# A diagonal-block inversion stage: pieces ordered by one list, and solved 16 x 16 blocks brought back dense

## The edit

The nested walk over pairs and steps gives way to one list, `LEVELS`, of single pieces for single chunks, which PE, DVE and ACT each follow. Semaphore counts are looked up from a piece's place in the list. The last merge's second product goes to bank 4 instead of the bank of the pair, and its `n1` half is kept in `inv` instead of `n1[x]`. The convolution of head 7 now stands ahead of that of head 6, each with its `silu`; the counts that they wait for are unchanged (`conv_silu(act, j)` waits for `conv_done` of j + 2, and each convolution adds 1). The solved blocks of 4 chunks come back in one transfer into `compact` (128 partitions x 16 units x 16 values), and a product with the mask `block_mask` writes `invT[c]` as a whole: on VectorE for chunks 0 and 1, on GpSimd for the rest. The zeroing of `invT` is gone. Cut to its core:

```diff
         cut = sb("cut", [P, 8])
+        block_mask = sb("block_mask", [P, BASES])
...
+        compact = r.take(BATCH * H4, BASE)
...
-        RECUR = [[(0, "ks")], [(0, "vn")], [(0, "ds")], [(1, "ks")], [(1, "vn")], [(1, "ds")], []]
-        PREPARE = {(0, 4): 0, (0, 5): 1, (0, 6): 2, (1, 0): 3, (1, 1): 4, (1, 4): 5, (2, 1): 6, (2, 4): 7}
...
+        LEVELS = [("turn", 0), ("cut", 0), ("n0", 0), ("turn", 1), ("n0", 1), ("cut", 1), ("conv", 7), ("silu", 7),
+                  ("x0", 0), ("x0", 1), ("n1", 0), ("conv", 6), ("n1", 1), ("x1", 1), ("x1", 0), ("silu", 6),
+                  ("tr", 1), ("tr", 0), ("turn", 3), ("solve", 0), ("b", 0), ("n2", 1), ("n0", 3), ("turn", 2),
+                  ("n2", 0), ("solve", 1), ("x0", 3), ("cut", 2), ("n0", 2), ("ks", 0), ("x2", 0), ("cut", 3),
+                  ("n1", 3), ("solve", 2), ("x0", 2), ("vn", 0), ("x1", 3), ("ds", 0), ("n1", 2), ("solve", 3),
+                  ("b", 1), ("ks", 1), ("x1", 2), ("cut", 4), ("tr", 3), ("x2", 1), ("b", 2), ("n2", 3), ("tr", 2),
+                  ("vn", 1), ("cut", 5), ("x2", 3), ("turn", 4), ("n2", 2), ("ds", 1), ("cut", 6), ("turn", 5),
+                  ("b", 3), ("x2", 2), ("ks", 2), ("turn", 7), ("n0", 5), ("turn", 6), ("n0", 4), ("x0", 5),
+                  ("b", 4), ("x0", 4), ("vn", 2), ("sel", 0), ("n1", 5), ("ds", 2), ("n1", 4), ("x1", 5), ("x1", 4),
+                  ("sel", 1), ("tr", 5), ("ks", 3), ("qd", 0), ("tr", 4), ("n0", 7), ("sel", 2), ("n2", 5),
+                  ("n0", 6), ("vn", 3), ("x0", 7), ("n2", 4), ("ds", 3), ("x2", 4), ("x0", 6), ("ks", 4), ("n1", 7),
+                  ("x2", 5), ("sel", 3), ("n1", 6), ("vn", 4), ("b", 5), ("x1", 7), ("ds", 4), ("b", 6), ("x1", 6),
+                  ("sel", 4), ("ks", 5), ("tr", 7), ("b", 7), ("n2", 7), ("tr", 6), ("vn", 5), ("n2", 6), ("x2", 7),
+                  ("ds", 5), ("x2", 6)]
...
+        def nth(kinds, kind, c):
+            return [at for at in LEVELS if at[0] in kinds].index((kind, c)) + 1
+        def n_product(kind, c):
+            return nth(("n0", "n1", "n2"), kind, c)
...
+        SOLVE_ROWS = ((1, 6), (6, 10), (10, 13), (13, BASE))
...
+        def last_block(x):
+            return heads(bank(4))[0:HALF_P, :, x * HALF_P:(x + 1) * HALF_P]
...
+        def full_inverse(eng, c):
+            shape = [P, H4, BASES, BASE]
+            u = H4 * (c % BATCH)
+            return eng.tensor_tensor(invT[c].rearrange("p (h b q) -> p h b q", h=H4, b=BASES),
+                                     compact[:, u:u + H4, :].unsqueeze(2).broadcast_to(shape),
+                                     block_mask[:, :].unsqueeze(1).unsqueeze(3).broadcast_to(shape), ALU.mult)
         def delta_dve(dve, step):
...
+            def level(kind, c):
+                x = c % 2
+                if kind == "turn":
+                    if c < 2:
+                        dve.wait_ge(inv_in, 16)
+                        step(full_inverse(dve, c))
+                    else:
+                        dve.wait_ge(inv_full, c - 1)
+                    if c in (2, 3):
+                        dve.wait_ge(raw_done, QU + 1)
+                    if c >= 4:
+                        dve.wait_ge(d_dx, n_second("x2", c - 4))
                     dve.transpose(inv[c % 4], invT[c]).then_inc(d_invx, 1)
...
+                elif kind == "x2":
+                    dve.wait_ge(d_dx, n_second(kind, c))
+                    dve.tensor_scalar(blocks(invT[c], 0, HALF_P, HALF_P), last_block(x), -1.0, None, ALU.mult
+                                      ).then_inc(d_inv, 1)
+                elif kind == "conv":
+                    conv_dve(dve, step, c)
+                elif kind == "solve":
+                    low_dve(dve, step, 1, *SOLVE_ROWS[c])
+                elif kind == "sel":
+                    selected_dve(dve, step, c)
+                elif kind == "qd":
                     queries_dve(dve, step)
...
+                elif kind == "b":
+                    pre_dve(dve, step, c, "b")
+                elif kind in ("ks", "vn", "ds"):
+                    rec(c, kind)
...
-            delta_pairs(pre, step_x, rec)
+            for kind, c in LEVELS:
+                level(kind, c)
...
+            def level(kind, c):
+                x = c % 2
+                if kind in ("n0", "n1"):
+                    act.wait_ge(d_n1, n_product(kind, c))
+                    act.activation(n1[x], bank(2 * x), ACT.Copy).then_inc(d_n1s, 1)
...
+                elif kind == "n2":
+                    act.wait_ge(d_n1, n_product(kind, c))
+                    act.activation(top(inv[c % 4])[HALF_P:P, :, :], top(bank(2 * x + 1))[HALF_P:P, :, :], ACT.Copy
+                                   ).then_inc(d_n1s, 1)
...
         def delta_pool(pool, step):
             low_pool(pool, step, 0)
-            pool.wait_ge(key_ready, 2)
-            pool.memset(inv_pairs[0], 0.0).then_inc(inv_zero, 1)
             pool.wait_ge(l2_done, 1)
             pool.wait_ge(d_exp, NBATCH)
             pool.tensor_copy(attnT, upper[:, OWN, :]).then_inc(own_kept, 1)
+            low_pool(pool, step, 1)
             pool.wait_ge(proj_mm, NJOBS)
-            pool.memset(inv_late, 0.0).then_inc(inv_zero, 1)
-            low_pool(pool, step, 1)
+            for c in range(2, NT):
+                pool.wait_ge(inv_in, 16 * (c // BATCH + 1))
+                full_inverse(pool, c).then_inc(inv_full, 1)
...
-        def inv_back_sp(sp, k, i):
-            inv_rows = inv_tab[k].rearrange("(u b) (p q) -> b p u q", b=BASES, p=BASE)
-            us = 2 * H4
-            sp.wait_ge(inv_zero, 3 if k + i else 2)
-            for b in range(BASES):
-                at = slice(BASE * b, BASE * (b + 1))
-                dst = inv_pairs[2 * k + i][at, :, :].rearrange("p c (h n) -> p (c h) n", h=H4)[:, :, at]
-                sp.dma_start(dst, inv_rows[b, :, us * i:us * (i + 1), :]).then_inc(inv_back[i], 16)
+        def inv_in_sp(sp, k):
+            if k:
+                sp.wait_ge(inv_full, BATCH - 2)
+                sp.wait_ge(d_invx, n_turned("turn", 1))
+            sp.dma_start(compact, inv_tab[k].rearrange("(u b) (p q) -> (b p) u q", b=BASES, p=BASE)).then_inc(inv_in, 16)
...
+                elif c == OWN:
+                    pe.wait_ge(d_kd, c)
+                    pe.wait_ge(d_bv, c)
+                    for x in range(2):
+                        pe.wait_ge(d_inv, nth(("x2",), "x2", OWN - 2 - x))
...
+            def level(kind, c):
+                x = c % 2
+                if kind in ("n0", "n1"):
+                    if kind == "n1":
+                        pe.wait_ge(d_invx, n_turned("x0", c))
                     else:
...
+                        pe.wait_ge(d_invx, n_turned("turn", c))
+                        if c >= 2:
+                            pe.wait_ge(d_top, nth(("tr",), "tr", c - 2))
+                    for h in range(H4):
+                        ins = pe.matmul(bank(2 * x)[:, hcol(h)], upper[:, c, hcol(h)], inv[c % 4][:, hcol(h)], start=True,
+                                        stop=True)
+                    ins.then_inc(d_n1, 1)
+                elif kind in ("x0", "x1"):
+                    pe.wait_ge(d_n1s, n_product("n" + kind[1], c))
+                    if kind == "x0" and c >= 2:
+                        pe.wait_ge(d_n1s, n_product("n2", c - 2))
+                    for h in range(H4):
+                        ins = pe.matmul(bank(2 * x + 1)[:, hcol(h)], n1[x][:, hcol(h)], invT[c][:, hcol(h)], start=True,
+                                        stop=True)
+                    ins.then_inc(d_dx, 1)
...
+                elif kind == "x2":
+                    pe.wait_ge(d_n1s, n_product("n2", c))
+                    if nth(("x2",), "x2", c) > 1:
+                        pe.wait_ge(d_inv, nth(("x2",), "x2", c) - 1)
+                    if c >= OWN - 1:
+                        pe.wait_ge(d_attn, 1)
+                    for h in range(H4):
+                        ins = pe.matmul(last_block(x)[:, h, :], inv[c % 4][HALF_P:P, h * HALF_P:(h + 1) * HALF_P],
+                                        invT[c][HALF_P:P, h * P + HALF_P:(h + 1) * P], start=True, stop=True)
+                    ins.then_inc(d_dx, 1)
...
-                    pe.wait_ge(d_inv, c + 1)
+                    pe.wait_ge(d_inv, nth(("x2",), "x2", c))
...
-                pe.wait_ge(d_attn, 1)
+                pe.wait_ge(d_inv, NT)
...
             inv_out_sp(sp, 0)
-            inv_back_sp(sp, 0, 0)
+            inv_in_sp(sp, 0)
             low_out_sp(sp, 1)
-            inv_back_sp(sp, 0, 1)
             low_in_sp(sp, 1)
             inv_out_sp(sp, 1)
-            inv_back_sp(sp, 1, 0)
-            inv_back_sp(sp, 1, 1)
+            inv_in_sp(sp, 1)
             load_weights(seg0["out"])
             sp.wait_ge(d_inv, NT)
             load_weights(seg0["out"] + 1)
...
+            step(pool.memset(block_mask[:, :], 1.0))
+            step(pool.affine_select(out=block_mask[:, :], in_=block_mask[:, :], compare_op=ALU.is_ge, fill=0.0, base=0,
```

(128 more changed lines are left out.)

## The program it belongs to

```python
Lmat = jnp.where(strict, jnp.einsum('bhnid,bhnjd->bhnij', kb, k) * decay, 0.0)
T = lax.linalg.triangular_solve(eye + Lmat, jnp.broadcast_to(eye, Lmat.shape),
                                left_side=True, lower=True, unit_diagonal=True)
u = T @ (v * beta[..., None])
w = T @ (kb * jnp.exp(G)[..., None])

def step(state, xs):
    u_c, w_c, a_c, qd_c, kd_c, gl_c = xs
    v_new = u_c - jnp.einsum('bhck,bhkv->bhcv', w_c, state)
    o = jnp.einsum('bhck,bhkv->bhcv', qd_c, state) + jnp.einsum('bhij,bhjv->bhiv', a_c, v_new)
    state = state * gl_c[..., None, None] + jnp.einsum('bhck,bhcv->bhkv', kd_c, v_new)
    return state, o
```

## Where the time went without the edit

| | before |
|---|---|
| time, median of 3 | 865.31 us |
| the profiled execution's own time | 866.83 us |
| its span, slowest core | 865.1 us |
| spans of the 8 cores | 857.7 to 865.1 us |
| PE busy | 670.0 us (77%) |
| DVE busy | 492.7 us (57%) |
| ACT busy | 304.8 us (35%) |
| POOL busy | 171.8 us (20%) |
| chain that ended last: PE, DMA, DVE | 33%, 32%, 23% |

### One profiled run, no edit

The page is one execution under the profiler, slowest core; times in us unless marked ns, Lnnn a source line. Parts: engine busy times, 40 slices in busy tenths (PEclk is TensorE's granted clock), DMA queues, the critical chain, the costliest instruction groups (busy, mean ns, idle before and its releaser), DMA issues.

```text
span 865.1 us, 8035 instructions; the slowest of 8 cores (857.7 to 865.1 us)
## 1 busy us (share of the span) xinstructions
PE 670.0 (77%) x2602; PEld 396.6 (46%) x2602; DVE 492.7 (57%) x1168; ACT 304.8 (35%) x685; POOL 171.8 (20%) x198
## 2 busy tenths in 40 slices
PE   2589999999868777999996786765747777587676
PEld 1487545445448767767485332322213232232222
DVE  0653857866987574444383845638474563844434
ACT  3423678588647221344313121211212021121111
POOL 2002001111010000000032352332415242143320
PEclk9599999999996888899998898797979788699989
DMA  8996946474210300321659999999999999999995
GB/s 232 331 268 185 295 138 214 147 243 130 77 25 8 103 1 1 119 101 49 197 189 326 323 335 335 333 336 330 338 330 325 336 330 334 330 330 338 327 325 182
DMA packets 51835, 199.00 MB, mean 230 GB/s; under 512 B 14609, under 2 KB 15377, under 8 KB 34129
## 3 DMA queue, kind: packets, MB, share of 16 engines
q0 software_dynamic: 23408, 151.27, 52.6%
q1 hardware_dynamic: 28386, 47.22, 18.0%
HBM read 197.39 MB, written 1.08 MB: 229 GB/s over the span
## 4 chain that ended last, share of the span: by engine, by line
PE 33%; DMA 32%; DVE 23%; ACT 5%; issue 4%; POOL 1%; SPq 1%; another core or an unknown queue 0%; POOLq 0%; DVEq 0%; ACTq 0%
DMA arena<-uv_tab,idx 23%; PE pair L1832 10%; DMA arena<-w_rows 4%; DVE arena L724 4%; PE pair L560 3%; DVE own_rows L672 3%; PE pair L1786 3%; DMA arena<-uv_tab,half_idx 3%; DMA arena<-x 2%; PE pair L1331 2%; PE pair L1657 2%; PE pair L1610 1%; PE pair L1575 1%; PE pair L1349 1%; PE pair L1387 1%
## 5 line engine op out<-in xcount | busy, mean ns | idle before, releaser
L1832 PE MATMUL pair<-arena,diag 128*128 128x512 f32 x512 | 269.6, 683 | 122.6 <-ACT diag L1862 121.6
L1941 DVE CUSTOM_DVE_ANT_0 arena<-arena 128x1024 f32<-128x1024 f32 x128 | 155.8, 1224 | 162.6 <-DMA arena<-uv_tab,idx 162.5
L1832 PEld LDWEIGHTS pair<-arena,diag 128*128 128x128 f32 x512 | 108.0, 219 | 283.6 <-ACT diag L1862 161.9
L1757 POOL DMA_INDIRECT arena<-uv_tab,idx x126 | 133.6, 1061 | 439.1 <-PE pair L1832 222.3
L2071 PE MATMUL pair<-arena 128*128 128x512 f32 (+1 forms) x368 | 141.2, 541 | 0.0
L1862 ACT ACTIVATE diag<-ident,act 128x128 f32<-128x128 f32 x128 | 45.5, 395 | 198.7 <-DVE act L1928 189.9
L2071 PEld LDWEIGHTS pair<-arena 128*128 128x128 f32 x368 | 64.4, 192 | 67.8 <-issue 67.8
L672 DVE SCALAR_TENSOR_TENSOR own_rows<-arena,c_sb,own_rows 128x512 f32<-128x512 f32 x64 | 48.0, 751 | 19.7 <-DMA arena<-w_rows 18.0
L1873 ACT ACTIVATE gel<-dots 128x2 f32<-128x2 f32 (+1 forms) x66 | 13.4, 203 | 110.8 <-DVE dots L1941 110.8
L688 POOL DMA_DIRECT2D arena<-w_rows x32 | 17.1, 536 | 105.2 <-DVE own_rows L672 105.2
L833 ACT ACTIVATE own_rows<-arena,cut 128x1024 f32<-128x1024 f32 x32 | 36.5, 1142 | 0.3
(11 more groups left out here) (316 smaller groups left out, 835.4 us busy)
## 6 DMA issues: line engine op xcount, KB each, us to landing
arena<-w_rows POOLq DMA_DIRECT2D x32, 512.0 KB, 5.5
arena<-w_in SPq DMA_DIRECT2D x6, 2048.0 KB, 17.9
arena<-w_mod SPq DMA_DIRECT2D x8, 1024.0 KB, 32.6
arena<-w_query SPq DMA_DIRECT2D x4, 2048.0 KB, 10.3
arena<-x SPq DMA_DIRECT2D x2, 2048.0 KB, 14.8
arena<-w_out SPq DMA_DIRECT2D x2, 2048.0 KB, 10.2
arena<-row_tab SPq DMA_DIRECT2D x2, 1024.0 KB, 6.6
arena<-row_tab SPq DMA_DIRECT2D x4, 512.0 KB, 4.5
```

The costliest lines, as they stand in the source:

```text
L1757: pool.indirect_dma_start(out=ring[j % RING], out_offset=None, in_=uv_tab[:, :], in_offset=row).then_inc(row_in[j % RING], 16)
L1832: ins = pe.matmul(bank(hf), diag[j % 4][:, :], uv[:, D + hf * HALF:D + (hf + 1) * HALF], start=(j == 0), stop=(j == NJ - 1))
L1941: dve.tensor_tensor_reduce(out=junk[j % 2], in0=uv[:, 0:D], in1=h2, scale=1.0, scalar=0.0, op0=ALU.mult, op1=ALU.add, accum_out=dots[:, j: ...
```

## Measured

New time over old: 0.975, so faster.

The kernel takes 844.95 us (median of 10 runs) where the kernel before, run beside it, takes 866.67 us (median of 10). The ratio is 0.975, with a 95% interval of 0.9737 to 0.9762: about 21.7 us faster.

A forecast was written before the change was run, and what follows sets the result against it. The prediction took TensorE, working in a fixed order, to bound the stage where merges and recurrence share it. Its terms were 865.3 - 9 (idle) - 1 (clock) + 2 (silu) = 857.3 us, range 847 to 868 us.

The forecast's parts named there:

- Half of the idle time would go: Between 260 and 360 us, where merges and recurrence share TensorE, half of its 18.2 us idle was to go: 9 us won.
- The clock would give 1 us: In the same stage, denser TensorE work was to lift some of the low-clock stretches: 1 us won.
- The early silu would cost 2 us: Head 7's silu, waiting for both convolutions, was to put ScalarE's next evictions roughly 3 us later; 2 us counted as loss.
- The dense return would be worth zero: Return of solved blocks: one transfer perhaps about 1 us shorter, but the mask product on VectorE stands behind it; zero counted.
- GpSimd makes the other inverses ahead of need: Inverses other than those of chunks 0 and 1: made by GpSimd before they are needed, with no cost counted.
- What is won would shorten the kernel by as much: Stage between 247 and 357 us: everything later hangs on its end, so its gain should shorten the whole kernel equally.

## Looking back

### Why the prediction was right in direction and wrong in size

The prediction was 857.3 us, 8 us faster, with a range of 847 to 868 us. The kernel takes 844.95 us, 21.7 us faster.

**The cause.** The order of the pieces. Before, every engine walked the chunks by pairs and steps, and TensorE waited for evictions inside a pair and at its border, on one core 14 times for 0.1 to 4.1 us between the first recurrence product and the attention's first score product. With all the rest of the change but this old order the kernel took 859.8 and 861.0 us, where the kernel before takes 860.5 us on that chip. With the new order and the old return of the blocks it took 837.1 us there. The gain lies between these two products, first of the recurrence and first of the scores: 83.0 us before, 62.7 us after, mean of the cores. Not shown is whether the new order could run without the banks that the change frees for it.

**Half of the idle time would go: too small.** The prediction let 9 us of 18.2 us idle go. From the first recurrence product to the first score product TensorE's idle time fell from 16.1 to 2.0 us, mean of the cores, nearly all of it; together with the start of the stage, where it grew by 1.9 us, it fell by 12.2 us. With pieces of several chunks in flight there is almost always one whose inputs are ready: a trace of the kernel after has TensorE busy for 19.4 to 19.65 us of every 20. The kernel before had VectorE and ScalarE busy for 47 and 20 of 83.5 us there, so both had room for another order; that was in the profile, and the half was a guess that didn't use it.

**The clock would give 1 us: the step that failed most.** It gave about 9 us: from the first merge product to the first score product the same 652 TensorE instructions were busy for 90.7 us before and 81.8 us after, mean of the cores. On one core, from the first recurrence product on, the granted clock was 0.86 before, a mix of the two levels of 1.2 and 2.4 GHz, and an instruction took 0.133 us. After, it was 1.00 with 0.114 us, and 510 instructions x 0.0197 us are 10.0 us. The Trainium skill says under "TensorE: Matmul & The Clock Gate", in Part 1, that "the default state is throttled, and activity releases the throttle". The traces agree: the low stretches went when the gaps went. With dummy products put into the gaps of the kernel before, the clock of the stretch rose from 0.86 to 0.92 and the busy time beyond the full-clock time fell from 10 to 4.6 us, while the kernel as a whole stayed the same (1.002, 0.9944 to 1.0097), for these products were 17 us of work. The prediction had the five granted clocks of 0.66 to 0.94 before it. They come to 18.8 us of lost full-speed time over 100 us, idle time included, and it could have counted a wait once as idle time and once more as the slow products beside it.

**The early silu would cost 2 us: named rightly, undersized.** Head 7's silu waits for a count that only both convolutions reach. After, ScalarE waited 7.4 us there and TensorE 4.1 us behind it. With heads 6 and 7 exchanged in the list the time from the first merge product to the first recurrence product fell from 26.7 to 20.5 us, and the kernel from 844.8 to 839.3 us on one chip, by 5.5 us. The prediction read the evictions as roughly 3 us later and counted 2 us; its own rows give 3.5 us (259.52 + 1.06 - 257.11), and measured from the first merge product they came 4.3 to 4.7 us later. It did not count the products that then ran at the low clock (16 of them took 3.5 to 3.8 us instead of 2.05). Still the time up to the first recurrence product didn't grow against before (28.8 to 27.9 us), in part because it now holds less work: 120 TensorE instructions instead of 144, and on one core 26 of ScalarE instead of 51, as most of the bisection rounds moved to later places.

The Trainium skill has the rule behind this under "PSUM — Partial Sum Buffer", in "Engine vs sequencer instructions": the queues of ScalarE, VectorE and GpSimd are strict first-in first-out. The trace agrees: the eviction's input had been ready on TensorE since about 259.6 us, and it ran at 262.59 us, behind the silu.

**The dense return would be worth zero: right, but not all that was said of it.** For the first chunks the transfer is in use 3.4 us after its issue instead of 5.0 us, and two mask products of 0.69 and 0.79 us give that back. The prediction also said that GpSimd makes the other inverses ahead of need. It doesn't: with the new order VectorE waited for its mask product for chunk 4 on all 8 cores, 0.7 to 3.4 us, and 7.4 us on one core in an execution on another chip, where TensorE waited 6.0 us behind it. With the old return put back under the new order VectorE waited up to 3.4 us for the transfers, so this comes of the new order, not of the mask product alone.

**What is won would shorten the kernel by as much: right.** The attention's first score product came 21.2 us earlier, and the last product of the experts 22.7 us earlier, mean of the cores.

**The sum.** With the measured terms, as means of the cores: 12.2 us idle + 9.0 us clock + 1.5 us behind the first score product = 22.7 us, with the silu's price inside the first two. The prediction had 9 + 1 - 2 = 8 us. The slowest core, by which the kernel is timed, gained 21.7 us.

### What to carry to other kernels

Where several engines walk a fixed nest of steps, look at the busy shares of all of them: if none is full, the order may be the limit. Here a list of single pieces of several chunks brought TensorE from 81% to 97% busy in the recurrence. Count TensorE's gaps twice, for the idle time and for the low clock of the products beside them, by the granted clock in the windows. After any reordering, check each counting semaphore against the new order: a wait that is still safe may now wait for one piece too many. And look at what the faster order reaches sooner: a transfer that used to come early may now come late.

### What the hardware showed that I had not expected

- On one core, 14 gaps of 0.1 to 4.1 us, all but one under 2 us and 15.5 us in a stretch of 83.5 us, went with a granted clock of 0.86, and 1.7 us in 62.4 us with 1.00. Filling gaps to 8.7 us idle of 88.7 us gave 0.92. Where one core of the kernel after waited 6.0 us for a late inverse, its idle time was 7.7 of 71.4 us and its clock 0.93.
- The same transfer of 128 KB from DRAM landed 2.9 to 9.6 us after its issue, by core and place in the kernel.
- At the start of the stage the cores of one execution differ. In the kernel after, the time from the first merge product to the first recurrence product is 25.0 to 25.7 us on four cores, with mean granted clocks of 0.76 to 0.86, and 30.3 to 30.7 us on the other four, with 0.66 to 0.72. The spans of these two groups are 833.8 and 842.9 us as means: 5.2 us of this come from that time, and 3.0 us from a first merge product that begins later. With the silu put right the same time is 20.0 to 22.0 us on 15 of the 16 cores of two traces and 24.0 us on one, with a clock of 0.71. Why it falls one way or the other is not shown.
